# Moving the by-rows value projection ahead of the last down unit in an eight-core conformer, gMLP and gated-FFN layer

## The edit

The stage `invv` of the tile two ahead moves from behind the last down unit (slot 16) to the end of slot 15, behind `in` 2 and `shift` and ahead of the last down unit. Nothing else differs; the bank plan and the order of the weight loads follow from the list.

```diff
                 put(12, n1[1], n1[2], n1[3], n2[0])
                 put(13, n2[1], ("in", far, 0))
                 put(14, n2[2], n2[3], ("in", far, 1))
-                put(15, ("in", far, 2), ("shift", far))
-                put(16, ("invv", far))
+                put(15, ("in", far, 2), ("shift", far), ("invv", far))
             else:
                 put(12, n2[0])
                 put(13, n2[1])
```

## What the kernel has to compute

```python
y = rms_norm(h, mix_norm_g)
z = y @ w_in + b_in            # 2048 columns: value | gate | u | v, 512 each
A = silu(LN(causal_dwconv31(value * sigmoid(gate))))
v = LN(gelu(v))                # per token, over the 512 channels of v
Bm = gelu(u) * (W_s_tril @ v + b_s)      # per block of 128 tokens, per head
h = h + concat([A, Bm]) @ w_out
y2 = rms_norm(h, ffn_norm_g)
g, v = split(causal_dwconv3(y2 @ w_up))
h = h + (silu(g) * v) @ w_down
out = rms_norm(h, final_norm_g)
```

## Baseline

| | before |
|---|---|
| time, median of 3 runs | 1629.42 us |
| the profiled execution's own time | 1626.37 us |
| its span, slowest core | 1624.8 us |
| PE busy | 1477.2 us (91%) |
| DVE busy | 914.4 us (56%) |
| ACT busy | 853.6 us (53%) |
| POOL busy | 451.2 us (28%) |
| PE in the chain that ended last | 66% of the span |

### Its profile

The page is one execution under the profiler, slowest core; times in us unless marked ns, Lnnn a source line. Parts: engine busy times, 40 slices in busy tenths (PEclk is TensorE's granted clock), DMA queues, the critical chain, the costliest instruction groups (busy, mean ns, idle before and its releaser), DMA issues.

```text
span 1624.8 us, 25215 instructions; the slowest of 8 cores (1618.3 to 1624.8 us)
## 1 busy us (share of the span) xinstructions
PE 1477.2 (91%) x7725; PEld 646.3 (40%) x7864; DVE 914.4 (56%) x1760; ACT 853.6 (53%) x1359; POOL 451.2 (28%) x380
## 2 busy tenths in 40 slices
PE   5747639989999999999999999999999999999997
PEld 2313315444433444344433444344433444344443
DVE  3642417544595447764495447764495537763782
ACT  3341426643676417753676417753576527752871
POOL 0100015320263004620263104520153204530570
PEclk9977969999999999999999999999999999999999
DMA  9899998954653465433663365444663465434642
GB/s 204 192 171 164 164 213 197 161 160 153 190 185 141 148 200 174 156 137 127 206 195 143 124 203 175 147 146 145 210 194 118 149 170 190 130 123 149 188 163 78
DMA packets 50625, 267.38 MB, mean 165 GB/s; under 512 B 6976, under 2 KB 7232, under 8 KB 26176
## 3 DMA queue, kind: packets, MB, share of 16 engines
q1 hardware_dynamic: 47184, 242.18, 48.1%
q0 software_dynamic: 3312, 23.59, 10.7%
HBM read 250.68 MB, written 40.37 MB: 179 GB/s over the span
## 4 chain that ended last, share of the span: by engine, by line
PE 66%; DMA 10%; ACT 8%; DVE 7%; issue 6%; another core or an unknown queue 2%; SPq 1%; POOL 1%; ACTq 0%; DVEq 0%; POOLq 0%
PE ps L453 42%; PE ps L582 17%; PE ps L522 6%; DMA ring<-scr 5%; ACT mx L618 2%; DMA scr<-w_all 2%; DMA ring<-w_all 2%; DVE xb L756 2%; DVE acc L872 1%; ACT L630 1%; ACT bb L706 1%; DVE acc L876 1%; DVE vln L789 1%; ACT acc L709 1%
## 5 line engine op out<-in xcount | busy, mean ns | idle before, releaser
L453 PE MATMUL ps<-y,ring 128*128 128x512 bf16 x3507 | 798.2, 384 | 86.0 <-DMA ring<-scr 57.5
L453 PEld LDWEIGHTS ps<-y,ring 128*128 128x128 bf16 x3584 | 348.8, 99 | 520.4 <-issue 126.6
L951 POOL TENSOR_TENSOR acc<-acc,bb 128x510 f32<-128x510 f32 x176 | 224.1, 1273 | 1058.9 <-DVE acc L872 1058.0
L582 PE MATMUL ps<-g,ring 128*128 128x512 bf16 x1383 | 308.3, 379 | 1.3
L927 POOL TENSOR_TENSOR g<-acc 128x510 bf16<-128x510 f32 x176 | 224.1, 1275 | 5.1 <-ACT acc L596 5.0
L582 PEld LDWEIGHTS ps<-g,ring 128*128 128x128 bf16 x1408 | 137.8, 98 | 166.1
L756 DVE SCALAR_TENSOR_TENSOR y<-xb,vecs_s,st_r 128x512 bf16<-128x512 f32 x128 | 86.2, 746 | 133.7 <-ACT st_r L633 133.7
L618 ACT ACTIVATE mx<-xb 128x512 bf16<-128x512 f32 x184 | 99.0, 615 | 116.9 <-PE ps L453 89.4
L704 ACT ACTIVATE acc<-ps,vecs_s 128x510 f32<-128x510 f32 x176 | 136.1, 773 | 32.5 <-PE ps L453 22.5
L879 DVE SCALAR_TENSOR_TENSOR acc<-ps,vecs_s,acc 128x510 f32<-128x510 f32 x176 | 131.7, 749 | 19.0 <-DVE acc L876 0.9
L709 ACT ACTIVATE acc<-ps,vecs_s 128x510 f32<-128x510 f32 x176 | 136.9, 778 | 6.9 <-PE ps L453 6.9
(11 more groups left out here) (123 smaller groups left out, 983.5 us busy)
## 6 DMA issues: line engine op xcount, KB each, us to landing
ring<-scr SPq DMA_DIRECT2D x164, 1024.0 KB, 5.0
scr<-w_all POOLq DMA_DIRECT2D x17, 1024.0 KB, 70.6
ash<-a SPq DMA_DIRECT2D x128, 135.0 KB, 6.0
xb<-xs SPq DMA_DIRECT2D x33, 512.0 KB, 5.8
outT<-xb SPq DMA_DIRECT2D x64, 256.0 KB, 6.3
ring<-scr SPq DMA_DIRECT2D x16, 768.0 KB, 4.2
ring<-w_all POOLq DMA_DIRECT2D x4, 1024.0 KB, 20.9
scr<-ring SPq DMA_DIRECT2D x4, 1024.0 KB, 26.2
```

The source lines that it names most:

```text
L453: mm = pe.matmul(out, lhsT, rhs, start=(i == 0), stop=(i == len(pairs) - 1))
L582: mm = pe.matmul(psb[b][:, :], rv[:, c, i * 128:(i + 1) * 128], g[:, f0 + c, :], start=f0 + c == 0, stop=f0 + c == NFC - 1)
L951: pool.tensor_tensor(out=ag[:, 2:TT], in0=ag[:, 2:TT], in1=bbuf[jj % 2][:, 2:TT], op=ALU.add).then_inc(p_add, 1)
```

## Timing with the edit

Slower: a run takes 1.1% more time than it did.

| | before | after |
|---|---|---|
| time, median of 6 runs | 1629.72 us | 1643.96 us |
| the profiled execution's own time | 1626.37 us | 1642.74 us |
| its span, slowest core | 1624.8 us | 1641.2 us |
| PE busy | 1477.2 us | 1485.1 us |
| mean granted clock of TensorE, median of the cores of each die | 0.972 and 0.972 | 0.967 and 0.967 |

The change made the kernel slower by 14.2 us, 0.9% (the medians). The ratio is 1.0108, 95% interval 1.0059 to 1.0157. Each median holds one run of about 1864 us, which the ratio leaves out; another of 1662.58 us, in which four cores showed a clock of 0.950 to 0.956, stays in it, widens the interval and lifts the ratio above that of the medians, 1.0087.

A forecast was written before the change was run, and what follows sets the result against it. TensorE was taken to bound the kernel at a tile's end. The up unit starting 1.6 us later, six times, about 9 us in all, gave 1638 us against 1629.72 us measured before; range 1628 to 1644 us.

The forecast's parts named there:

- Where the wait goes: TensorE, six tile ends: the 1.01 us wait ahead of the value projection moves to the next tile's first up group.
- Why it grows: VectorE, tile's end: the four down adds, 0.69 us each, now stand behind the value projection's chain of 9.74 us.
- How much it grows: Next tile's up unit: starts near 791.3 instead of 789.70, 1.6 us later, at each of six places.
- What the wait costs: TensorE at the up unit: 1.6 us later, six times, about 9 us, with no further cost counted.
- What was counted as nothing on the other engines: ScalarE and VectorE reach the up unit with less behind them; nothing counted back.
- The strongest other side: Tile's end: VectorE's adds or the bank's turn fit behind the down unit; six waits go, about 6 us: 1623 us.

## Review

### Why the prediction was right about the wait and wrong about its cost

The main cause of the 14.2 us: at the end of each of six tiles TensorE now waits 2.2 us or more, where it waited 1.01 us, for VectorE to empty one PSUM bank, and in the profiled execution behind 37 of these 48 waits (six on each of eight cores) TensorE's granted clock falls: over the next 3.5 us it is 0.51 to 0.69 of full, where it stays at 1.00 behind the other 11. The longer waits are 7.5 us (13.6 against 6.1 us, on every core), the falls 7.8 us (4.6 a core, of 1.69 us each). With the turn of the banks moved on by one, and the new order kept, the wait and the falls were gone and the kernel took 1622.2 us.

- **Where the wait goes: right.** It was said that the wait ahead of the value projection would not vanish but move to the first up unit, since the bank plan's next bank is again that of the last down group. The bank plans of both kernels bear this out at all six places. The trace shows the six waits there, and none ahead of the projection; with another bank they were gone.
- **Why it grows: right.** It was said that the down adds, the four adds that empty the last down unit's banks, would stand behind the projection's chain on VectorE (bias add, then statistics once ScalarE's Gelu is done, four times, 9.7 us in all). They ran in one piece of 2.48 us after the chain. With the adds put back ahead of the chain's statistics, nothing else changed, the wait was 1.11 us and the kernel took 1630.41 us, the time of before within the interval (ratio 0.9997 to 1.0018).
- **How much it grows: a little too high.** The up unit was put 1.6 us later at each place. From the projection's or down unit's start behind the third input projection to the up unit it took 13.04 us before and 14.23 us after, 1.19 us more; the four adds behind one another took 2.48 us and not 4 x 0.69 = 2.76 us, and the forecast started from a row of 23 matmuls in which the first of 24 (so many on core 3) is not recorded, about 0.2 us late. Over the six places the waits grew by 7.5 us, where about 9 us was forecast.
- **What the wait costs: the step that failed.** The sum ended with "1.6 us later, six times: about 9 us": it took the up unit to run at full speed once it starts, and so put the clock behind the longer wait at nothing without saying why. Behind the wait of 1.01 us in the kernel before the matmuls do run at full speed; behind 2.2 us they mostly didn't. The 63 matmuls took 15.66 us instead of 13.97 us at most places, because the clock had fallen, and this term, 7.8 us, is as large as the longer waits themselves. The trace of the kernel before held a sign of it: at one place near the start, on every core, TensorE idled 2.5 us, ran 16 narrow matmuls (2 columns) in 0.54 us and idled 1.0 to 1.4 us more, and the 16 full-width matmuls behind took 4.6 to 6.5 us, where the same took 3.61 us ahead of the wait. That the fall belongs to the idleness was shown by eight extra matmuls laid into each wait: the up unit waited for the same add as before, but the clock stayed full at all 48 places and the kernel took 1636.51 us, 7.45 us less. So where 8.6 us more was forecast (1638 us), 14.2 us more came out by the medians (1643.96 us). That this lies just inside the range's upper end of 1644 us is luck: the wait had been sized too long, and the falls weren't counted.
- **What was counted as nothing on the other engines: right.** It was said that ScalarE and VectorE reach the up unit with less behind them, and that this gives nothing back. TensorE's other waits from 330 us on stay as they were: each of those over 1.4 us in all is within 0.1 us of before.
- **The strongest other side** was that the six waits go and 1623 us results. That is what the new order does once the first up group takes another bank: 1622.2 us. The 6.9 us under the kernel before (1629.09 us beside it) are about the six waits of 1.01 us. Whether the same step of the banks in the old order gives as much wasn't run.

### What to carry to other kernels

When work is moved to hide a wait, ask which buffer is next in turn after the move: here the wait went along with the bank, and VectorE's list had meanwhile put the emptying of that bank behind a chain of 9.7 us. Price a new wait of TensorE by its length and by what the matmuls behind it take: here 2.2 us of idleness carried another 1.69 us at most places, while 1.0 to 1.1 us carried none. The Trainium skill, "Perfetto Trace Analysis", section "Identifying Performance Opportunities", says that the same gap repeating on the engine that should be saturated can mean too little buffer space for the next tile. Here the trace agrees only in part: it was one bank out of eight, and choosing another for the next group was enough.

### What the runs showed of the hardware that was not expected

The granted clock fell behind an idle time of TensorE as short as 2.2 us, after a stretch of dense matmuls, and not always: at 37 of 48 places (2.19 to 2.56 us idle). Behind idle times of 1.01 us (before), of 1.11 to 1.12 us (down adds put ahead of the projection's statistics) and of 0.47 to 0.84 us (extra matmuls in the wait) it fell at none of 48 each. The place near the start of the kernel before, where an idle time of 1.0 to 1.4 us stood right behind another of 2.5 us and the clock was low, is not among these. What parts the 11 places without a fall from the others stays open: their idle times are as long (2.19 to 2.56 us), and the share of the DMA engines behind them was as high.
